# Cross-attention memory loaded once per layer as rows, its transposed form made on TensorE

## The chip, the cores and the metric

The program runs on all eight cores of one Trainium2 chip (trn2). The metric is the device time of the slowest core, in microseconds. Cores 0 to 6 each compute a part of the prompt group, core 7 computes the sample group. All cores run the same instructions on different data and nothing is exchanged between them.

## The reference, cut to what matters

Two layers, model width 2048, 256 prompt tokens, 32 sample tokens, 256 memory tokens. Each layer is a token mixer, a cross-attention into the memory and an MLP, each followed by a layer norm.

```
def cross_attention(x, mem_k, mem_v, wq, wo):
    q = (x @ wq).reshape(B, T, MEM_HEADS, MEM_HEAD_DIM)      # 4 heads of 512
    s = einsum('bqhd,bkhd->bhqk', q, k) * MEM_HEAD_DIM**-0.5
    o = einsum('bhqk,bkhd->bqhd', softmax(s), v)
    return o @ wo
# prompt: mem_k = mem_prompt @ xa_wk[l], mem_v = mem_prompt @ xa_wv[l]
# sample: mem_k, mem_v = cache_mem_k[l], cache_mem_v[l]
```

The kernel folds the key and value projections into the query side: scores are `(q wk^T) mem^T`, and the output is `(p mem) wv`. So the same code serves both groups: on the prompt cores `mem` is the memory and `wk`, `wv` are weights.

## The kernel before

Each core owns 52 rows of activations (`OWN`). Every activation is held as a high and a low fp32r part, side by side as 104 stationary columns (`PAIR`). Weights come from HBM in chunks of 128 x 2048 f32 (1 MB), from the query projection on in pairs (2 MB), into a ring of 12 slots (`RAW`). The order of all chunks is fixed by the class `Plan`: SyncE issues the loads in that order and waits before each for its slots to be used. For each half chunk (128 x 1024) ScalarE writes the high part (`WHIGH`, line 764, a ring of 6 halves) and VectorE the low part (`WLOW`, line 1079). TensorE then runs eight matmuls of 512 columns per chunk (lines 423 and 424). Four chunks make one tile of 512 output columns.

The stage that matters here is the query projection `wq{l}` of layer l: 16 chunks, 4 tiles. After a tile ScalarE copies its sums to `Y` (`evacuate`, line 775), TensorE transposes and adds the two halves behind the first chunk of the next tile (`transpose_tile`, line 440), and ScalarE and VectorE split the result into `QS` (`high`, line 782, and `low`, line 1084). The calls `ahead` put the splits of later chunks between these steps: ScalarE and VectorE execute strictly in the written order. Before tile 0 stands the layer norm `ln{l}0` (`residual`, `normed`), which ends in `XS`. Behind the stage stands `wk{l}`: 16 tiles of one chunk, whose first matmul waits for the last `low` of `wq{l}`.

The memory is loaded twice per layer by GpSimd, in `memory(l)`: as rows into `MEM_V` (2 MB, line 1023) and in transposed form into `MEM_KT` (2 MB, line 1025). `MEM_KT` shares its place with the gains `GB` and so is loaded only when the layer norm is over. It is read by `scores` (line 677), from the fourth tile of `wk{l}` on. `MEM_V` is read by `means` (line 699), from the fourteenth.

Of the kernel before, what the change touches and what calls it, by code (L numbers as in the profile page):

```python
# [44 lines left out]
FOLDING = 3  # L45
# [127 lines left out]
def build(nc, a, o):  # L173
# [230 lines left out]
    def _(pe):  # L404
# [250 lines left out]
        for l in range(DEPTH):  # L655
            if l == 1:
# [10 lines left out]
                    last.then_inc(post_ready, 1)  # L667
                layer("pool", 4, fold_tile, needs=("band", 3))
                normed("ln10")
            layer(f"wq{l}", 4, transpose_tile, needs=(f"ln{l}0", 3))  # L670

            def scores(pair, n, l=l):

                pe.wait_ge(post_used, post[f"wk{l}", 8 * pair + 2 * n + 1] + 1)
                pe.wait_ge(sem("mem_kt_in"), 16 * (l + 1))
                for k in range(4 * n, 4 * n + 4):
                    last = MM(ps[0:PAIR, 4 + pair, 0:NMEM], QLX[pair][:, k, :, :].rearrange("p h n -> p (h n)"),  # L677
                              MEM_KT[:, k, :], start=(k == 0), stop=(k == NK - 1))
                if n == 3:
                    last.then_inc(sem("xa_scores"), 1)  # L680
# [9 lines left out]
            def means(i, l=l):  # L690

                p, pair = post[f"pm{l}", i], i // 4
                free_post(p)
                pe.wait_ge(sem("xa_pt_out"), 2 * l + pair + 1)
                pe.wait_ge(sem("mem_v_in"), 16 * (l + 1))
                for kk in range(4):
                    k = 4 * (i % 4) + kk
                    for m in range(2):
                        last = MM(ps[:, post_bank(p), kk * PAIR:(kk + 1) * PAIR], MEM_V[:, m, k * P:(k + 1) * P],  # L699
                                  PXT[:, m, :], start=(m == 0), stop=(m == 1))  # L700
                last.then_inc(post_ready, 1)
# [48 lines left out]
    def _(act):  # L750
# [172 lines left out]
        for l in range(DEPTH):  # L923
            if l == 1:
                root("ln02")
                for g in range(4):
                    high(post["band", g])
                layer_folded("pool", 4)
                normed("ln10")
            layer_transposed(f"wq{l}", 4, high)  # L930

            def exponentials(pair, l=l):
                act.wait_ge(sem("xa_max"), 2 * l + pair + 1)
                A(SX[0:PAIR, :], ps[0:PAIR, 4 + pair, 0:NMEM], ACT.Exp, scale=XA_SCALE,
                  bias=NEG_PEAK[0:PAIR, pair:pair + 1], accum_out=EXP_SUM[0:PAIR, pair:pair + 1]).then_inc(sem("xa_exp"), 1)

            for i in range(16):
                evacuate(f"wk{l}", i, then=FOLDING)
                if i == 10:
                    exponentials(0)  # L940
                if i in (13, 14):
                    high(post[f"pm{l}", 2 * i - 26])
                    high(post[f"pm{l}", 2 * i - 25])
            exponentials(1)
            for i in range(4):
                evacuate(f"wv{l}", i, then=FOLDING if 0 < i < 3 else 0)
                high(post[f"wv{l}", i])
                if i == 0:
                    for j in range(4, 8):
                        high(post[f"pm{l}", j])  # L950
            layer_folded(f"wo{l}", 4)
            normed(f"ln{l}1")
            for i in range(16):
                evacuate(f"up{l}", i, then=FOLDING if i < 15 else 0)
                squared_relu(post[f"up{l}", i])
                if l == 0 and i + 1 in MEM_BEHIND:
                    q = MEM_BEHIND.index(i + 1)
                    act.wait_ge(sem("mem_in"), 16 * (q + 1))
                    if q:
                        act.wait_ge(*used(chunk["mem_out", 2 * q - 1]))  # L960
                    A(MEM_HIGH[:, :, :], MEM_RAW[:, :, :], ACT.Copy).then_inc(sem("mem_high"), 1)
                if l == 0 and i == MEM_BEHIND[-1] + 1:
                    act.wait_ge(*used(chunk["mem_out", 7]))
                    A(MEM_OUT[:, :, :, :].rearrange("p n m c -> p (n m) c"), ps[:, 4:8, :], ACT.Copy
                      ).then_inc(sem("mem_out"), 1)
            layer_folded(f"down{l}", 4)
# [7 lines left out]
    def _(pool):  # L974
# [45 lines left out]

        def memory(l):

            G.dma_start(MEM_V[:, :, :], a[f"mem_v{l}"]).then_inc(sem("mem_v_in"), 16)
            normalised(f"ln{l}0")
            G.dma_start(MEM_KT[:, :, :], a[f"mem_kt{l}"]).then_inc(sem("mem_kt_in"), 16)
            pool.wait_ge(sem("xa_scores"), 2 * l + 2)
            gains(f"ln{l}1")
            normalised(f"ln{l}1")
            gains(f"ln{l}2")
# [497 lines left out]
def core_arrays(v, core):  # L1527
# [15 lines left out]
    if sample:  # L1543
# [5 lines left out]
         for x in (v["conv_w"][0], v["conv_b"][0])]  # L1549
# [2 lines left out]
    cols = slice(core * D // NCORES, (core + 1) * D // NCORES)  # L1552
    c["w_mem_out"] = in_pairs(np.stack([chunks_of(np.concatenate([v["xa_wk"][l][:, cols], v["xa_wv"][l][:, cols]], 1))
                               for l in range(DEPTH)], 1).reshape(-1, P, CHUNK))
    for l in range(DEPTH):
        k, mv = ((v["cache_mem_k"][l, 0], v["cache_mem_v"][l, 0]) if sample else (v["mem_prompt"][0],) * 2)
        c[f"mem_kt{l}"] = by_feature(k)
        c[f"mem_v{l}"] = mv.reshape(2, P, D).transpose(1, 0, 2)
    c |= position_tables(core, end)
    swap = np.zeros((ROPE, ROPE), np.float32)  # L1560
    swap[np.arange(ROPE), np.arange(ROPE) ^ (ROPE // 2)] = 1.0
# [56 lines left out]
```

## Time and profile before

| | us |
|---|---|
| median of three runs | 1503.6 (1502.84 to 1527.37) |
| profiled execution | 1507.84 |
| its slowest core, first to last instruction | 1506.1 (core 0) |
| its fastest core | 1494.1 (core 7) |
| DVE busy, core 0 | 1215.0 (81%) |
| PE busy, core 0 | 1261.5 (84%) |
| ACT busy, core 0 | 1010.2 (67%) |

The profile shows one execution, and its detail here is that of core 0. Its span is 1.7 us shorter than that execution's own time, and 4.2 us lie between that time and the median. Engines are PE (TensorE matmul), PEld (its weight loads), DVE (VectorE), ACT (ScalarE), POOL (GpSimd), SP (SyncE). A matmul's duration in the trace includes its pipeline, so what a row of matmuls costs is read from the distance between their starts.

### The profile page before, as it was taken

Reading aid. Unit: us, or ns where it says so; the run is one execution under the profiler, and the core shown is the slowest. Engines: PE = TensorE matmul, PEld = TensorE weight load, DVE = VectorE, ACT = ScalarE, POOL = GpSimd, SP = SyncE. Lnnn points to the kernel's source line nnn. Section 1 sums busy time; section 2 is a strip of 40 time slices with the busy share of each in tenths; the row PEclk is TensorE's granted clock in tenths of the full one; section 3 lists DMA queues with packets and bytes.
Section 4 is the critical chain, followed back from the end, with each engine's and each line's share of the span. In section 5 each row is a group of like instructions: output and inputs, shape, how many; then the busy total and the mean of one; then the engine's idle time right before and its main releaser. Section 6 shows DMA issues by size and latency. Waiting matters only on the chain.

```text
span 1506.1 us, 15009 instructions; the slowest of 8 cores (1494.1 to 1506.1 us)
## 1 busy us (share of the span) xinstructions
PE 1261.5 (84%) x5510; PEld 851.1 (57%) x5510; DVE 1215.0 (81%) x1295; ACT 1010.2 (67%) x1213; POOL 84.0 (6%) x92
## 2 busy tenths in 40 slices
PE   5999679899988999878778869999978877777786
PEld 5787446687655766655344446786545544544343
DVE  5867999766997887877777789768999887877777
ACT  4637668766865876766666638767868777766664
POOL 1000300002012000000000030002020000000000
PEclk9999799998777999979999969999989999999998
DMA  9982999998999999999999999997999999999994
GB/s 274 337 303 100 280 331 325 336 335 265 323 335 336 306 334 332 340 331 341 341 346 343 344 333 337 341 324 255 335 341 341 341 340 338 338 338 342 339 341 156
DMA packets 38493, 478.92 MB, mean 318 GB/s; under 512 B 4562, under 2 KB 4690, under 8 KB 6850
## 3 DMA queue, kind: packets, MB, share of 16 engines
q1 hardware_dynamic: 36000, 463.52, 91.6%
q0 software_dynamic: 2160, 14.01, 2.9%
q8 instruction: 44, 0.72, 0.2%
q10 hardware_dynamic: 260, 0.43, 0.1%
q14 instruction: 29, 0.24, 0.0%
HBM read 476.00 MB, written 1.95 MB: 317 GB/s over the span
## 4 chain that ended last, share of the span: by engine, by line
DMA 36%; PE 35%; DVE 22%; ACT 4%; issue 2%; POOL 1%; SPq 1%; DVEq 0%; ACTq 0%
DMA RAW<-in_w_layer 30%; DVE WLOW L1079 16%; PE ps L423 10%; PE ps L424 9%; PE ps L440 3%; ACT WHIGH L764 3%; PE ps L699 2%; DMA RAW<-in_w_pool 2%; PE ps L677 2%; DMA RAW<-in_w_memory 2%; PE ps L509 1%; PE ps L511 1%; PE ps L510 1%; PE ps L484 1%; PE ps L485 1%
## 5 line engine op out<-in xcount | busy, mean ns | idle before, releaser
L1079 DVE TENSOR_TENSOR WLOW<-RAW,WHIGH 128x1024 fp32r<-128x1024 f32 x874 | 1023.6, 1230 | 168.2 <-ACT WHIGH L764 167.6
L764 ACT ACTIVATE WHIGH<-RAW 128x1024 fp32r<-128x1024 f32 x874 | 857.7, 1047 | 240.1 <-DMA RAW<-in_w_layer 197.4
L423 PE MATMUL ps<-WHIGH,QS 128*104 128x512 f32 x720 | 314.7, 437 | 68.0 <-DVE WLOW L1079 56.8
L424 PE MATMUL ps<-WLOW,QS 128*104 128x512 f32 x720 | 297.3, 413 | 0.0
L423 PE MATMUL ps<-WHIGH,HS 128*104 128x512 f32 x512 | 231.4, 452 | 75.9 <-DVE WLOW L1079 73.1
L423 PEld LDWEIGHTS ps<-WHIGH,QS 128*104 128x104 f32 x720 | 128.7, 179 | 167.7 <-DVE WLOW L1079 92.3
L424 PE MATMUL ps<-WLOW,HS 128*104 128x512 f32 x512 | 214.0, 418 | 0.0
L423 PEld LDWEIGHTS ps<-WHIGH,HS 128*104 128x104 f32 x512 | 92.4, 180 | 187.1 <-DVE WLOW L1079 144.4
L424 PEld LDWEIGHTS ps<-WLOW,QS 128*104 128x104 f32 x720 | 129.1, 179 | 36.2
L423 PE MATMUL ps<-WHIGH,XS 128*104 128x512 f32 x304 | 132.7, 436 | 17.7 <-DVE WLOW L1079 12.6
L424 PE MATMUL ps<-WLOW,XS 128*104 128x512 f32 x304 | 126.9, 418 | 0.0
L775 ACT ACTIVATE Y<-ps 104x512 f32<-104x512 f32 x110 | 65.0, 591 | 73.0 <-PE ps L424 72.5
L424 PEld LDWEIGHTS ps<-WLOW,HS 128*104 128x104 f32 x512 | 93.0, 182 | 23.1
L440 PEld LDWEIGHTS ps<-TABLES,Y 104*128 104x128 f32 x672 | 90.3, 199 | 27.1 <-issue 20.4
L440 PE MATMUL ps<-TABLES,Y 104*128 104x52 f32 x672 | 88.6, 276 | 13.6 <-ACT Y L775 13.6
L423 PEld LDWEIGHTS ps<-WHIGH,XS 128*104 128x104 f32 x304 | 55.4, 182 | 59.9 <-DVE WLOW L1079 31.0
L509 PE MATMUL ps<-XW_HIGH,WHIGH 128*128 128x260 f32 (+1 forms) x176 | 52.0, 295 | 16.5 <-DVE WLOW L1084 13.1
L424 PEld LDWEIGHTS ps<-WLOW,XS 128*104 128x104 f32 x304 | 55.6, 183 | 16.4
L1015 POOL PARTITION_BROADCAST GB<-GB x48 | 61.8, 1409 | 35.1 <-DMA GB<-in_ln_gb 35.1
L423 PE MATMUL ps<-WHIGH,PMS 128*104 128x512 f32 x128 | 55.0, 430 | 2.1 <-DVE WLOW L1079 2.0
L424 PE MATMUL ps<-WLOW,PMS 128*104 128x512 f32 x128 | 52.7, 412 | 0.0
L511 PE MATMUL ps<-XW_HIGH,WLOW 128*128 128x260 f32 (+1 forms) x176 | 50.8, 289 | 0.0
(197 smaller groups left out, 918.4 us busy)
## 6 DMA issues: line engine op xcount, KB each, us to landing
RAW<-in_w_layer SPq DMA_DIRECT2D x160, 2048.0 KB, 28.5
RAW<-in_w_memory SPq DMA_DIRECT2D x32, 2048.0 KB, 23.2
RAW<-in_w_first SPq DMA_DIRECT2D x42, 1024.0 KB, 17.6
RAW<-in_w_mem_out SPq DMA_DIRECT2D x4, 2048.0 KB, 19.7
MEM_V<-in_mem_v POOLq DMA_DIRECT2D x2, 2048.0 KB, 16.3
MEM_KT<-in_mem_kt POOLq DMA_DIRECT2D x2, 2048.0 KB, 18.2
RAW<-in_w_pool SPq DMA_DIRECT2D x2, 2048.0 KB, 30.1
XW_RAW<-in_x_window SPq DMA_DIRECT2D x4, 520.0 KB, 10.4
```

The source lines that it names most:

```text
L423: MM(out, x, high, start=(j == 0 and kk == 0), stop=False)
L424: last = MM(out, x, low, start=False, stop=(j == per - 1 and kk == 3))
L440: last = MM(ps[:, post_bank(p), m * OWN:(m + 1) * OWN], Y[0:PAIR, t % 4, m * P:(m + 1) * P], SUM[0:PAIR, :], start=True, stop=True)
L484: MM(out, MEM_HIGH[:, kk, rows], high, start=first, stop=False)
L509: MM(out, high, XW_HIGH[:, k, :], start=(k == 0), stop=False)
L511: last = MM(out, low, XW_HIGH[:, k, :], start=False, stop=(k == NK - 1))
L677: last = MM(ps[0:PAIR, 4 + pair, 0:NMEM], QLX[pair][:, k, :, :].rearrange("p h n -> p (h n)"), MEM_KT[:, k, :], start=(k == 0), stop=(k == ...
L699: last = MM(ps[:, post_bank(p), kk * PAIR:(kk + 1) * PAIR], MEM_V[:, m, k * P:(k + 1) * P], PXT[:, m, :], start=(m == 0), stop=(m == 1))
L764: A(WHIGH[:, high_slot(c1, half), 0:width], RAW[:, raw_slot(c1), half * width:(half + 1) * width], ACT.Copy).then_inc(chunk_high, 1)
L775: A(Y[0:PAIR, t % 4, :], ps[0:PAIR, acc_bank(t), :], ACT.Copy).then_inc(evacuated, 1)
L1015: G.partition_broadcast(GB[0:OWN, m, cols], GB[0:1, m, cols], OWN).then_inc(sem("gains_in"), 1)
L1079: V.tensor_tensor(WLOW[:, raw_slot(c1), cols], RAW[:, raw_slot(c1), cols], WHIGH[:, high_slot(c1, half), 0:width].bitcast(f32), ALU.subtra ...
```

## The change

- `MEM_KT` is not loaded any more. `MEM_V` is loaded at the same place of GpSimd's queue as before, now from one array `mem_rows` for both layers.
- Behind the first chunk of each tile of `wq{l}` TensorE transposes eight blocks of 128 x 128 of `MEM_V` against the identity (32 per layer) into banks 4 to 7, which the layer norm's transposes have left. Before the first of them it waits for `mem_v_in`.
- ScalarE copies the transposed blocks from PSUM to `MEM_KT` in eight copies of 128 x 512 per layer, two behind each `high` of `wq{l}`.
- `scores` waits for these copies instead of a load.
- On core 7 the memory rows are the identity, and the cached keys and values stand in the first 256 rows of the weights `w_memory{l}`, whose size and load are as before.

```diff
-            layer(f"wq{l}", 4, transpose_tile, needs=(f"ln{l}0", 3))
+            def memory_transposes(i, l=l):
+                if i == 0:
+                    pe.wait_ge(sem("mem_v_in"), 16 * (l + 1))
+                for j in (2 * i, 2 * i + 1):
+                    if j >= 4:
+                        pe.wait_ge(sem("mem_kt_out"), 8 * l + j - 3)
+                    for n in range(4):
+                        k, m = 2 * j + n // 2, n % 2
+                        last = nc.tensor.transpose(ps[:, 4 + j % 4, n * P:(n + 1) * P], MEM_V[:, m, k * P:(k + 1) * P], ID[:, :])
+                    last.then_inc(sem("mem_kt_sums"), 1)
+            def wq_behind(i):
+                if i:
+                    transpose_tile(f"wq{l}", i - 1)
+                memory_transposes(i)
+            pe.wait_ge(post_used, post[f"ln{l}0", 3] + 1)
+            for i in range(4):
+                run_tile(f"wq{l}", i, lambda i=i: wq_behind(i))
+            transpose_tile(f"wq{l}", 3)
...
-                pe.wait_ge(sem("mem_kt_in"), 16 * (l + 1))
+                pe.wait_ge(sem("mem_kt_out"), 8 * (l + 1))
...
-            layer_transposed(f"wq{l}", 4, high)
+            def keys_out(j, l=l):
+                act.wait_ge(sem("mem_kt_sums"), 8 * l + j + 1)
+                A(MEM_KT[:, 2 * j:2 * j + 2, :], ps[:, 4 + j % 4, :].rearrange("p (k n) -> p k n", k=2), ACT.Copy
+                  ).then_inc(sem("mem_kt_out"), 1)
+            act.wait_ge(sem("ln_x"), 4 * (LNS.index(f"ln{l}0") + 1))
+            for i in range(4):
+                evacuate(f"wq{l}", i, then=FOLDING if i < 3 else 0)
+                high(post[f"wq{l}", i])
+                keys_out(2 * i)
+                keys_out(2 * i + 1)
...
-            G.dma_start(MEM_V[:, :, :], a[f"mem_v{l}"]).then_inc(sem("mem_v_in"), 16)
-            normalised(f"ln{l}0")
-            G.dma_start(MEM_KT[:, :, :], a[f"mem_kt{l}"]).then_inc(sem("mem_kt_in"), 16)
+            G.dma_start(MEM_V[:, :, :], a["mem_rows"]).then_inc(sem("mem_v_in"), 16)
```

ScalarE, from the splits behind the layer norm to the copy of `wq` tile 1, before. WHIGH are weight splits, Y the copies of sums, QS the high parts:

```order
L764 ACTIVATE WHIGH<-RAW 128x1024 x10
L775 ACTIVATE Y<-ps 104x512
L764 ACTIVATE WHIGH<-RAW 128x1024 x2
L782 ACTIVATE QS<-ps 128x4x52
L764 ACTIVATE WHIGH<-RAW 128x1024 x6
L775 ACTIVATE Y<-ps 104x512
```

The same stretch of ScalarE in the changed kernel:

```order
L783 ACTIVATE WHIGH<-RAW 128x1024 x10
L794 ACTIVATE Y<-ps 104x512
L783 ACTIVATE WHIGH<-RAW 128x1024 x2
L801 ACTIVATE QS<-ps 128x4x52
L951 ACTIVATE MEM_KT<-ps 128x512 x2
L783 ACTIVATE WHIGH<-RAW 128x1024 x6
L794 ACTIVATE Y<-ps 104x512
```

Two copies stand behind each QS step and ahead of six weight splits and the next tile's copy.

TensorE, the end of the first chunk of `wq` tile 0 and the start of the second, before:

```order
L423 MATMUL ps<-WHIGH,XS 104x512 [waits chunk_split]
L424 MATMUL ps<-WLOW,XS 104x512
L423 MATMUL ps<-WHIGH,XS 104x512
L424 MATMUL ps<-WLOW,XS 104x512
L423 MATMUL ps<-WHIGH,XS 104x512 [waits chunk_split]
```

The same place of TensorE in the changed kernel:

```order
L423 MATMUL ps<-WHIGH,XS 104x512 [waits chunk_split]
L424 MATMUL ps<-WLOW,XS 104x512
L423 MATMUL ps<-WHIGH,XS 104x512
L424 MATMUL ps<-WLOW,XS 104x512
L679 MATMUL ps<-TABLES,MEM_V 128x128 [waits mem_v_in]
L679 MATMUL ps<-TABLES,MEM_V 128x128 x7
L423 MATMUL ps<-WHIGH,XS 104x512 [waits chunk_split]
```

Eight transposes and a wait for the load of the rows now stand ahead of the second chunk.

## Rows read from the trace of the kernel before

**Rows 1.** Page, total of what the DMA engines moved.

```profile
DMA packets 38493, 478.92 MB, mean 318 GB/s; under 512 B 4562, under 2 KB 4690, under 8 KB 6850
```

**Rows 2.** Chain of waits, layer 0, `wq` to `wk`: start, us, what.

```profile
241.67 24.89 DMA RAW<-in_w_memory
...
273.02 0.75 PE ps L423
...
278.89 0.36 PE ps L424
```

**Rows 3.** Chain of waits, layer 1, the same stage.

```profile
908.03 13.72 DVE WLOW L1079 x12
...
940.76 6.81 DVE WLOW L1079 x6
...
947.91 0.66 PE ps L423
...
951.55 0.25 PE ps L423
```

**Rows 4.** Instructions of TensorE in order, both layers' `wq`: start, us, what, idle before.

```profile
227.87 0.76 PE L423 MATMUL ps<-WHIGH,XS 128*104 128x512 f32 x1 [0.84 <-DVE XS L1084]
...
907.52 0.75 PE L423 MATMUL ps<-WHIGH,XS 128*104 128x512 f32 x1 [0.84 <-DVE XS L1084]
...
910.81 0.40 PE L423 MATMUL ps<-WHIGH,XS 128*104 128x512 f32 x1
...
923.22 0.48 PE L423 MATMUL ps<-WHIGH,XS 128*104 128x512 f32 x1 [0.21 <-DVE WLOW L1079]
...
943.87 0.39 PE L424 MATMUL ps<-WLOW,XS 128*104 128x512 f32 x1
```

**Rows 5.** Windows before the stall ends: us, busy by engine, PEclk, DMA share, GB/s.

```profile
340.00:370.00 30.00, 29.24 (x148) 23.00 (x149) 17.85 (x22) 16.91 (x22) 7.98 (x9) 0.84 0.83 257
1000.00:1040.00 40.00, 37.09 (x225) 30.11 (x224) 26.29 (x32) 20.44 (x28) 10.22 (x9) 1.00 0.70 247
```

**Rows 6.** Loads of the memory's transposed form: starts, and time to landing.

```profile
L1025 POOL DMA_DIRECT2D MEM_KT<-in_mem_kt x2: 537/542/548, 226.6 to 906.3; - x2
...
DMA to landing us min/median/max: 18.1/18.2/18.2
```

**Rows 7.** Window of `wq` in layer 0: columns as in Rows 5.

```profile
246.00:266.00 20.00, 17.22 (x76) 10.93 (x76) 17.32 (x17) 13.16 (x16) 0.00 (x0) 1.00 1.00 324
```

**Rows 8.** Instructions of ScalarE in order, layer 1, `wq`.

```profile
916.56 0.60 ACT L775 ACTIVATE Y<-ps 104x512 f32<-104x512 f32 x1
917.05 2.00 ACT L764 ACTIVATE WHIGH<-RAW 128x1024 fp32r<-128x1024 f32 x2
919.31 0.34 ACT L782 ACTIVATE QS<-ps 128x208 fp32r<-128x208 f32 x1 [0.26 <-PE ps L440]
...
925.56 0.60 ACT L775 ACTIVATE Y<-ps 104x512 f32<-104x512 f32 x1 [0.23 <-PE ps L424]
...
928.67 0.34 ACT L782 ACTIVATE QS<-ps 128x208 fp32r<-128x208 f32 x1 [0.62 <-PE ps L440]
...
944.30 0.60 ACT L775 ACTIVATE Y<-ps 104x512 f32<-104x512 f32 x1
```

**Rows 9.** TensorE in order near 61 us: transposes of 128 x 97 blocks.

```profile
61.03 1.03 PE L584 MATMUL ps<-TABLES,CKT 128*97 128x128 f32 x8
62.00 0.46 PE L591 MATMUL ps<-TABLES,CQ 52*128 52x52 f32 x4
```

**Rows 10.** Matmuls that read `MEM_V`, in `means`: duration ns min/median/max, first and last start.

```profile
L699 PE MATMUL ps<-PXT,MEM_V x256: 275/275/357, 321.8 to 1034.1; 128*128 128x104 f32 x128
```

**Rows 11.** Loads of `MEM_V`: both, then layer 1's alone with its landing.

```profile
L1023 POOL DMA_DIRECT2D MEM_V<-in_mem_v x2: 572/582/591, 179.7 to 895.8; - x2
...
L1023 POOL DMA_DIRECT2D MEM_V<-in_mem_v x1: 572/572/572, 895.8 to 895.8; - x1
...
DMA to landing us min/median/max: 17.1/17.1/17.1
```

More of the change, by code:

```diff
@@ L694, in means @@
                 pe.wait_ge(sem("xa_pt_out"), 2 * l + pair + 1)
-                pe.wait_ge(sem("mem_v_in"), 16 * (l + 1))
                 for kk in range(4):
@@ L1554, in core_arrays @@
                                for l in range(DEPTH)], 1).reshape(-1, P, CHUNK))
[L1555 to L1558, printed above, removed]
+    mem = np.eye(NMEM, D, dtype=np.float32) if sample else v["mem_prompt"][0]
+    c["mem_rows"] = mem.reshape(2, P, D).transpose(1, 0, 2)
     c |= position_tables(core, end)
@@ L1580 @@
                "pool_scale": v["pool_scale"]}
-    eye = np.eye(D, dtype=np.float32)
+    first_rows = lambda x: np.concatenate([x, np.zeros((D - NMEM, D), np.float32)])
     prompt = {f"w_memory{l}": memory_weights(v["xa_wk"][l], v["xa_wv"][l]) for l in range(DEPTH)}
-    cached = memory_weights(eye, eye)
-    sample = {f"w_memory{l}": cached for l in range(DEPTH)}
+    sample = {f"w_memory{l}": memory_weights(first_rows(v["cache_mem_k"][l, 0]), first_rows(v["cache_mem_v"][l, 0]))
+              for l in range(DEPTH)}
     maps = [{"in_" + n: x for n, x in (shared | (prompt if c < PROMPT_CORES else sample) | core_arrays(v, c)).items()}
```

## Prediction

> **What bounds the kernel now.** I read the page's totals first, to see how large a share of the traffic the removed loads are: 4.19 MB of 478.92 MB [rows 1], or 0.9%. If every byte were on the path, that would be the scale of the result, some 13 us. Next I read the chain of waits in the two stages that the change touches, because a share of the whole says nothing about a stage. The two layers differ there.
>
> In layer 0 the query projection `wq0` starts on TensorE at 227.87 [rows 4] and the next stage, `wk0`, at 273.02 [rows 2]: 45.15 us. Inside lies a DMA piece of 24.89 us, which ends at 266.56: ScalarE cannot write the high parts of the chunks of `wk0` before they land, and its copy of the last sums of `wq0` stands behind those in its queue. So this stage ends by a transfer. In layer 1 the same stage goes from 907.52 [rows 4] to 947.91 [rows 3]: 40.39 us, and its chain is VectorE's weight splits without a break, with no DMA piece. It has nine pieces from 908.03 to 947.87, of which the first and the last of splits are shown. The difference, 45.15 - 40.39 = **4.76 us**, is what data that come late cost in layer 0; 40.39 us is what VectorE needs in either layer.
>
> What follows is the same in both: `wk` and the attention are bound by TensorE, and before they end the ring of 12 slots is full and the DMA engines idle (share 0.83 between 340 and 370, 0.70 between 1000 and 1040) [rows 5]. The stream of weights starts again when TensorE frees slots. So a shift of the start of `wk` goes through to all that comes after, earlier or later, although the long MLP stages behind are fed at the pace of the DMA.
>
> **The load that goes.** `MEM_KT` was issued at 226.6 in layer 0 and landed 18.2 us later at most [rows 6], well ahead of 266.56. It shared the DMA engines with the weights at 324 GB/s and a share of 1.00 [rows 7], so the 2.097 MB delayed all behind them by 2.097/324 = 6.5 us. Without it the pair for `wk0` lands at about 260.1. That is more than the 4.76 us that the stage can lose before VectorE binds as in layer 1, so I count **-4.76 us**. In layer 1 no wait for data is on the path: **0**.
>
> One thing comes with it. In layer 0 TensorE idles several us ahead of 273.02, and the matmuls of `wk0` start at 0.43 us distance, the lower level of the granted clock (1.2 GHz), up to 278.89: 14 of them. In layer 1, with less idle ahead, the lower level ends with the eighth, at 951.55 [rows 2, 3]. The upper level (2.4 GHz) has 0.23 us. Since the new stage should end like that of layer 1, six matmuls win 0.2 us each: **-1.2 us**, in a stretch in which TensorE binds.
>
> **The copies that ScalarE gets.** Eight per layer, each of 128 x 512 from PSUM; the nearest row is the copy of 104 x 512, 0.60 us long, with the next instruction starting 0.49 us after it (916.56 to 917.05) [rows 8]. Behind them in ScalarE's queue wait six weight splits and the next tile's copy of sums, and for these VectorE and TensorE wait. Two of the eight come after the last `high` and delay only splits that `wk` needs late. Six are ahead of the last copy of sums, at 944.30, which starts with no idle before it. What can take them in is ScalarE's own idle time: 0.26, then 0.23 and 0.62 in the tile shown and nearly the same in the next [rows 8], in all 1.9 us. Six times 0.49 is 2.9, so the last copy is 1.0 us late (by whole durations, 3.6 - 1.9 = 1.7 us). From that copy on, all steps to the first matmul of `wk` follow one another. VectorE's own work should not be delayed by it: ScalarE's six splits end by 944.3 and are 0.96 us apart, so the first is ready at 939.4, and VectorE starts on it at 940.76 [rows 3, 8], a cover of 1.4 us.
>
> **The transposes.** 32 per layer. The only blocks of this size that the trace shows being transposed are eight of 128 x 97: they start at 61.03 and the next group at 62.00, 0.121 us each [rows 9]. I take this, since shape, type and instruction are the same: 3.9 us per layer. The bound above is 0.275 us, the duration of a matmul on `MEM_V` [rows 10], as though nothing overlapped; below, nothing at all is not excluded, if they fell into waits. TensorE's slack: from the second chunk's first matmul at 910.81 to the last one's end at 944.1 [rows 4] are 33.3 us, in which it does 120 matmuls at 0.232 us (from 910.81 to 923.22 there are 48 and one `transpose_tile` with practically no gap) and three `transpose_tile` of 0.83: 27.8 + 2.5 = 30.3. The slack is 3.0 us, all of it after 923.22. So 3.9 us of transposes make the stage 0.9 us longer, beside and not on top of ScalarE's 1.0: **+1.0 us** in each layer.
>
> **The wait that is new.** Before, TensorE needed `MEM_V` in the fourteenth tile of `wk`; now it needs it behind the first chunk of `wq`. In layer 0 the load is issued at 179.7 and landed long before 227.87. In layer 1 it is issued at 895.8, behind the gains of `ln10` in GpSimd's queue, and takes 17.1 us: 912.9 [rows 11]. TensorE is through with the first chunk at 910.81 [rows 4]. It stands for **2.1 us**, with the whole weight stream behind it, at a moment when it has no slack; then 2.1 + 3.9 - 3.0 = 3.0 us replace the 1.0 of layer 1. Bounds: 0, if the load lands sooner by 2 us, and 4 if it lands as much later.
>
> **Sum.** Layer 0: -4.76 - 1.2 + 1.0 = -5.0. Layer 1: +3.0. Together **-2.0 us** against the profiled execution, 1506.1 to 1504.1 in span and 1507.84 to 1505.8 in time. The profiled execution was 4.2 us above the median of 1503.6, so the forecast is **1501.6 us**.
>
> **The rivals.**
> *Bytes are the path everywhere.* Then both loads pay: -2 x 6.5 = -12.9, or 1490.7 us. For it: the DMA share is 1.00 in `wq` [rows 7] and most of the kernel. Against it: layer 1's chain has no DMA piece in this stage, and the engines idle later in both [rows 5]. 7%.
> *The transposes do not overlap* (the side that is slower than before). The mechanism: in `wq`, eight transposes behind each first chunk occupy TensorE for their whole durations, it becomes the bound of the stage, and the ring of high parts stops ScalarE and then VectorE. At 0.275 us each they are 8.8 us per layer, 5.8 over the slack. Layer 0: -4.76 - 1.2 + 5.8 = -0.2; layer 1: 5.8 + 2.1 = +7.9; in all +7.7, or 1511.3 us. It turns the sign from 0.154 us per transpose on (64 x 0.154 - 6.0 + 2.1 - 4.76 - 1.2 = 0). Against it: the 0.121 us of [rows 9], beside which stand durations over 0.2 us too. 13%.
> The Trainium skill, in "TensorE: Matmul & The Clock Gate", Part 4: PE-mode transpose, speaks for this rival: it puts a 128 x 128 transpose at about 275 ns in the context of one kernel. By that rule the time would be that of this rival; the trace's distance between starts disagrees.
> *Layer 0 gives nothing back.* If what holds the pair for `wk0` is not the bytes of `MEM_KT` but when slots come free or what the neighbouring core takes, the stage stays at 45.2 us with the new work hidden in its waits, and layer 1 still loses 3.0: 1506.6 us. For it: the load in the chain was issued only at 241.67, when a slot came free. Against it: it then took 24.89 us to land [rows 2], several times its own 6.5 us of transfer, so it queued behind other bytes. 15%.
>
> **How the numbers follow.** The forecast has 60%, the rivals 7, 13 and 15, other things 5. The likeliest case alone reaches from 1497 to 1506: from no wait for `MEM_V` and copies that hide, to 4 us of wait. For 8 in 10 the range takes in the third rival and most of the second, **1495 to 1511**, and leaves out the first. 2% is 30 us, about what a measurement of this kernel can tell from no change; no mechanism here reaches it. Faster by more 2%, slower by more 3%, within it 95%.
>
> **What would show it.** In the changed profile: transposes about 0.12 us apart; in layer 0 from the first matmul of `wq` to the first of `wk` 41 to 42 us, with fewer waits of ScalarE for data; in layer 1 about 43.4 us instead of 40.39, with an idle piece of TensorE near 2 us behind the first chunk that ends by `MEM_V`'s load; the DMA still idle near 360 and 1030. It is wrong if layer 0 stays at 45, if layer 1 stays at 40.4, or if a shift at the start of `wk` does not reach the end.

## The result, and the profile after

The changed kernel takes 1510.53 us (median of 8 runs, 1505.4 to 1515.11), the kernel before 1504.93 us (8 runs on the same chip, 1502.84 to 1527.37). The ratio is 1.0039, with a 95% interval from 1.0027 to 1.0051: 5.9 us slower, give or take 1.8. Within 2%, but on the other side of the forecast.

The profiled execution of the changed kernel took 1510.49 us; its slowest core is core 4 with a span of 1508.7 us, where before it was core 0. All rows of after are of core 4 unless a sentence says otherwise. The time is that of the slowest core, which differs from run to run, so beside it I use a steadier figure below, **the mean of the cores**: the spans of the eight cores averaged, then averaged over the runs. It is given as a difference to the kernel before on the same chip, with a 95% interval. In some executions of any of these kernels the cores of one die run at a lower granted clock and take over 1% longer than the others: ratios and means of the cores leave these out, the medians do not.

The total of the traffic, as in [rows 1], in the changed kernel:

```profile
DMA packets 38205, 474.72 MB, mean 315 GB/s; under 512 B 4530, under 2 KB 4658, under 8 KB 6818
```

The bytes are gone as announced, 4.20 MB less.

**Layer 0.** The chain of waits of the changed kernel from `wq0` to `wk0` (start, us, what), as [rows 2]:

```profile
228.22 0.75 PE ps L423
...
243.21 9.17 DVE WLOW L1106 x8
252.38 0.28 DVE QS L1111
252.67 9.08 DVE WLOW L1106 x8
261.75 0.28 DVE QS L1111
262.04 6.81 DVE WLOW L1106 x6
...
269.18 0.76 PE ps L423
...
272.50 0.23 PE ps L424
```

The DMA piece of 24.89 us is gone, VectorE's splits take its place, and the stage lasts 269.18 - 228.22 = 40.96 us. The lower level of the clock (1.2 GHz, matmuls 0.43 us apart) is over with the eighth matmul of `wk0`, at 272.50, where before 14 ran at it. On the mean of the eight cores the stage went from 44.0 to 41.2 us. The 14 are the most of any core before, the others had 7 to 13. From the first to the sixteenth matmul of `wk0` it is 5.55 us before and 5.08 after in the mean, so the clock gave back 0.5 us and not 1.2.

**Layer 1.** TensorE's instructions in order in the first tile of `wq1`, changed kernel, as [rows 4]:

```profile
901.79 0.75 PE L423 MATMUL ps<-WHIGH,XS 128*104 128x512 f32 x1 [0.84 <-DVE XS L1111]
...
904.90 0.63 PE L424 MATMUL ps<-WLOW,XS 128*104 128x512 f32 x1
907.49 1.97 PE L679 MATMUL ps<-TABLES,MEM_V 128*128 128x128 f32 x8 [1.96 <-DMA MEM_V<-in_mem_rows]
909.11 0.78 PE L423 MATMUL ps<-WHIGH,XS 128*104 128x512 f32 x1
...
910.84 0.40 PE L423 MATMUL ps<-WHIGH,XS 128*104 128x512 f32 x1
...
946.63 0.47 PE L423 MATMUL ps<-WHIGH,QS 128*104 128x512 f32 x1 [1.05 <-DVE QS L1111]
```

The line of the transposes, L679, carries in brackets what TensorE waited for: 1.96 us for the load of the rows. The stage lasts 946.63 - 901.79 = 44.84 us on this core; the eight cores range from 41.5 to 44.8 and have 42.8 us in the mean, against 40.4 before. Their waits for the rows range from 0 to 1.96 us, 0.7 in the mean. Behind the stage the clock gives a part back: on this core `wk1` begins at the upper level, and its first sixteen matmuls take 3.55 us, where on the same core before they took 6.29; in the mean of the cores it is 4.67 against 5.36. The load itself, and TensorE's two groups that read `MEM_V` (columns: duration ns min/median/max, first and last start), as [rows 10, 11]:

```profile
L718 PE MATMUL ps<-PXT,MEM_V x256: 275/275/327, 316.7 to 1030.8; 128*128 128x104 f32 x128
...
L679 PE MATMUL ps<-TABLES,MEM_V x64: 270/273/476, 231.6 to 937.3; 128*128 128x128 f32 x64
L1052 POOL DMA_DIRECT2D MEM_V<-in_mem_rows x2: 574/584/593, 180.1 to 890.1; - x2
...
DMA to landing us min/median/max: 14.0/15.7/17.4
```

How the clock and the DMA stand around the wait, windows of the changed kernel (us, busy by engine, PEclk, DMA share, GB/s):

```profile
900.00:905.00 5.00, 4.16 (x15) 2.78 (x14) 4.14 (x8) 4.36 (x6) 0.00 (x0) 0.50 0.45 156
905.00:908.00 3.00, 1.04 (x5) 0.51 (x4) 3.00 (x4) 2.00 (x3) 0.00 (x0) 0.50 0.05 22
908.00:911.00 3.00, 3.00 (x12) 2.54 (x11) 1.21 (x2) 0.00 (x0) 0.00 (x0) 0.55 0.00 0
```

and of the kernel before, the same core 4:

```profile
898.00:901.00 3.00, 2.75 (x7) 1.93 (x8) 2.43 (x3) 3.00 (x4) 0.00 (x0) 0.50 1.00 350
901.00:904.00 3.00, 3.00 (x9) 2.10 (x8) 3.00 (x4) 2.67 (x4) 0.00 (x0) 0.56 1.04 377
904.00:907.00 3.00, 3.00 (x14) 2.18 (x13) 3.00 (x4) 3.00 (x4) 0.00 (x0) 1.00 0.99 306
```

Two things are to be seen. Before, the granted clock is at its upper level (2.4 GHz) from 904 on, 6 us behind the stage's start; in the changed kernel TensorE stands still from 905.5 to 907.5 and the clock is at the lower level until about 910.8, through all eight transposes. And the DMA engines, full before, are empty: the removed load of layer 1 had lain where they have nothing else to do, since the ring of weights is full and waits for TensorE. After the wait ScalarE's queue has less idle than it needs. Its instructions in tiles 1 to 3 of `wq1`, as [rows 8]:

```profile
915.68 0.60 ACT L794 ACTIVATE Y<-ps 104x512 f32<-104x512 f32 x1 [0.67 <-PE ps L424]
916.17 1.99 ACT L783 ACTIVATE WHIGH<-RAW 128x1024 fp32r<-128x1024 f32 x2
918.36 0.34 ACT L801 ACTIVATE QS<-ps 128x208 fp32r<-128x208 f32 x1 [0.20 <-PE ps L440]
918.60 1.08 ACT L951 ACTIVATE MEM_KT<-ps 128x512 f32<-128x512 f32 x2
919.55 5.81 ACT L783 ACTIVATE WHIGH<-RAW 128x1024 fp32r<-128x1024 f32 x6
925.24 0.61 ACT L794 ACTIVATE Y<-ps 104x512 f32<-104x512 f32 x1
...
943.72 0.65 ACT L794 ACTIVATE Y<-ps 104x512 f32<-104x512 f32 x1
```

Two copies take 1.08 us together, 0.95 to the next instruction, and from 918.60 to the last copy of sums at 943.72 no row shows idle time. Last, the windows of [rows 5] in the changed kernel, where the DMA engines idle ahead of the end of the attention:

```profile
340.00:370.00 30.00, 28.77 (x161) 21.55 (x159) 23.70 (x25) 21.68 (x27) 8.04 (x8) 1.00 0.89 269
1000.00:1040.00 40.00, 37.49 (x225) 29.65 (x224) 26.42 (x32) 23.72 (x32) 9.41 (x9) 1.00 0.85 266
```

**Where the time went.** The first matmul of each stage, mean of the eight cores, from the records of TensorE in the two profiled executions:

| stage | before, us | after, us | difference |
|---|---|---|---|
| `wq0` | 227.8 | 228.3 | +0.5 |
| `wk0` | 271.8 | 269.5 | -2.3 |
| `wo0` | 388.4 | 385.0 | -3.4 |
| MLP of layer 0, up | 438.1 | 434.5 | -3.6 |
| MLP of layer 0, down | 667.1 | 665.7 | -1.4 |
| pool | 874.2 | 873.7 | -0.5 |
| `wq1` | 901.3 | 900.8 | -0.5 |
| `wk1` | 941.7 | 943.6 | +1.9 |
| `wo1` | 1058.3 | 1059.4 | +1.1 |
| MLP of layer 1, down | 1298.1 | 1300.1 | +2.0 |
| end | 1499.7 | 1503.0 | +3.3 |

Layer 0 wins 3.6 us up to its MLP and has 0.5 left behind it; layer 1 loses 2.4 in its stage, has 0.8 of that back at `wo1`, and is later again behind it, 3.3 at the end. These are single executions, so the experiments had to say which of this is the change's.

### The profile page after: what moved, and what is told of

Read it like the earlier page. It is cut to its first block, busy times and chain, and to the rows that moved or that the text cites. A ratio compares the mean times of both kernels' runs of the same rounds, so it can differ in the third digit from the quotient of the medians.

```text
span 1508.7 us, 15151 instructions; the slowest of 8 cores (1494.6 to 1508.7 us)
## 1 busy us (share of the span) xinstructions
PE 1254.7 (83%) x5574; PEld 849.5 (56%) x5574; DVE 1214.3 (80%) x1295; ACT 1015.2 (67%) x1229; POOL 81.2 (5%) x90
## 4 chain that ended last, share of the span: by engine, by line
DMA 36%; PE 31%; DVE 25%; ACT 4%; POOL 2%; issue 2%; SPq 1%; DVEq 0%; ACTq 0%
DMA RAW<-in_w_layer 32%; DVE WLOW L1106 19%; PE ps L423 8%; PE ps L424 7%; ACT WHIGH L783 2%; PE ps L440 2%; PE ps L718 2%; PE ps L697 2%; POOL GB L1044 2%; PE ps L509 1%; DMA MEM_V<-in_mem_rows 1%; PE ps L511 1%; PE ps L510 1%; PE ps L484 1%; PE ps L485 1%
## 5 line engine op out<-in xcount | busy, mean ns | idle before, releaser
L423 PE MATMUL ps<-WHIGH,QS 128*104 128x512 f32 x720 | 311.1, 432 | 74.6 <-DVE WLOW L1106 63.8
L424 PE MATMUL ps<-WLOW,QS 128*104 128x512 f32 x720 | 293.6, 408 | 0.0
L510 PE MATMUL ps<-XW_LOW,WHIGH 128*128 128x260 f32 (+1 forms) x176 | 51.2, 291 | 0.0
```

Of the source, the lines that this page charges most:

```text
L423: MM(out, x, high, start=(j == 0 and kk == 0), stop=False)
L424: last = MM(out, x, low, start=False, stop=(j == per - 1 and kk == 3))
L510: MM(out, high, XW_LOW[:, k, :], start=False, stop=False)
```

## The experiments

Four series, each on one chip, each with runs of the kernel before between them. Sixteen entries: ten new kernels, two of them twice, and the kernel before and the changed kernel twice each.

### Series 1: one layer alone, the load earlier, the bytes put back

`e1_layer0_only`: layer 1 is as before; `e2_layer1_only`: layer 0 is as before. The edit, at each of the places that the change touches (the second with `TURNED = (1,)`):

```diff
+TURNED = (0,)
+            if l in TURNED:
...
                 for i in range(4):
                     run_tile(f"wq{l}", i, lambda i=i: wq_behind(i))
                 transpose_tile(f"wq{l}", 3)
+            else:
+                layer(f"wq{l}", 4, transpose_tile, needs=(f"ln{l}0", 3))
...
+            if l not in TURNED:
+                normalised(f"ln{l}0")
+                G.dma_start(MEM_KT[:, :, :], a["mem_kt"]).then_inc(sem("mem_kt_in"), 16)
```

> The change in layer 0 alone: transposes and copies in wq0, no load of the transposed form there; layer 1 loads it as before. Nothing is left out of the computation. Theory P (the shift at the start of wk0 reaches the end, as predicted): 2 to 4 us faster than before. Theory B (the rival of now: what layer 0 wins at wk0 is given back in the MLP stages of layer 0, which run at the pace of the DMA): the start of wk0 is again 2 to 3 us earlier in the mean of the cores, wq1 starts as before, and the time is within 1 us of before. If the copies and transposes cost in ways that I do not see, it is slower.

> The change in layer 1 alone; layer 0 loads the transposed form as before. Nothing is left out. Both theories: the stage from the first matmul of wq1 to the first of wk1 takes 42 to 45 us instead of 40.4, and the time is 2 to 4 us above before. With theory B it accounts for all of the change's loss (5 us or so); with theory P it costs more than that, since layer 0 pays back: the changed kernel is 5.9 us slower, so this one alone would be 8 us or so slower.

Measured: layer 0 alone 1489.97 us, ratio 0.9993 [0.9962, 1.0025], mean of the cores -0.1 +- 1.5 us. Layer 1 alone 1494.24 us, ratio 1.0019 [0.9975, 1.0063], mean of the cores +1.9 +- 1.3 us. Layer 0 gives nothing, layer 1 costs. And the trace of `e2_layer1_only` shows why layer 0 gives nothing here: with the load of `MEM_KT` in its old place, `wq0` takes 40.4 us on five of the eight cores, 40.9 to 44.1 on the others, 41.2 in the mean, the same 41.2 as in `e1_layer0_only` without the load. With neither the load nor the transposes it takes 40.4 on every core (`e11_no_keys`, series 3). So on this chip the load made the stage 0.8 us late, and the transposes and copies cost the same 0.8: there was next to no lateness to give back.

`e3_early_rows`: the changed kernel, but layer 1's load of the rows stands ahead of the gains of `ln10` in GpSimd's queue.

```diff
+            if l == 0:
+                G.dma_start(MEM_V[:, :, :], a["mem_rows"]).then_inc(sem("mem_v_in"), 16)
-            G.dma_start(MEM_V[:, :, :], a["mem_rows"]).then_inc(sem("mem_v_in"), 16)
...
+        G.dma_start(MEM_V[:, :, :], a["mem_rows"]).then_inc(sem("mem_v_in"), 16)
         gains("ln10")
```

> The changed kernel with one edit: in layer 1 the load of the memory rows stands ahead of the gains of ln10 in GpSimd's queue instead of behind them. Theory: the 2 us wait for the rows behind the first chunk of wq1 goes, and with it the longer stretch at the lower clock that followed it on two cores; the stage takes 41 to 41.5 us instead of 42 to 45, and the time is 2 to 3 us below the changed kernel. Rival (the transposes and the copies cost, not the wait): the stage stays above 42 and the time within 1 us of the changed kernel.

Measured: 1498.13 us, ratio 1.0043 [1.0006, 1.0080], mean of the cores +7.2 +- 1.9. The stage itself got shorter, 893.35 to 934.76 = 41.4 us in the mean against 42.6 in `e2_layer1_only`, but the time did not. What waited for the gains of `ln10` in this kernel, core 0 (us, times):

```profile
  DMA GB<-in_ln_gb: 19.1, 1
...
  PE ps L466: 11.3, 3
```

and in the changed kernel itself, in series 3, core 4:

```profile
  DMA GB<-in_ln_gb: 7.6, 1
...
  PE ps L466: 7.6, 3
```

The small row of the gains queues behind the 2 MB ahead of it, 19.1 us instead of 7.6, and TensorE waits 11.3 us for the layer norm instead of 7.6. From the first matmul of the pool to that of `wq1` it is 29.5 us in the mean of the cores, against 27.2 in `e2_layer1_only`. So the wait changed its place and grew: 2.3 us more ahead of the stage for 1.2 less in it. The rest of the 5.4 us by which this kernel is above `e2_layer1_only` is not explained.

`e4_spare_load`: the changed kernel, and 2 MB per layer loaded again at the old moment, into a place that nothing reads.

```diff
+    SPARE = at("SPARE", [P, 2, D], "BIG", 16384)
...
+                if i == 13 and l in (0, 1):
+                    act.wait_ge(sem("spare_in"), 16 * ((0, 1).index(l) + 1))
...
+            if l in (0, 1):
+                normalised(f"ln{l}0")
+                G.dma_start(SPARE[:, :, :], a["mem_rows"]).then_inc(sem("spare_in"), 16)
```

> The changed kernel with a load of 2 MB per layer put back at the place where the transposed form was loaded, into a place that nothing reads. So against the changed kernel it gives the price of the bytes alone, against before the price of the transposes, copies and the earlier wait. Theory P: the start of wk0 is 2 to 4 us later than in the changed kernel and the time 2 to 4 us above it (1.006 of before). Theory B: wk0 later by the same, the time within 1 us of the changed kernel (1.004 of before). In layer 1 both expect the load to cost nothing, since the DMA engines idle there without it.

Measured: 1500.43 us, ratio 1.0036 [1.0001, 1.0071], mean of the cores +5.3 +- 1.5. Against the sum of the two layers alone (+1.8 +- 2.0) that would be 3.5 us for 4.2 MB, but the changed kernel itself wasn't in this series, and it was 4.7 us above before in series 3. So this run is inconclusive on the price of the bytes; `e11_no_keys` asks it better.

### Series 2: the data of the change

`e6_old_arrays`: the changed kernel reads its rows from one array per layer and keeps the old arrays as inputs. `e7_none_turned`: both forms are loaded and nothing is transposed, but the arrays are shared by the layers and core 7's memory are identity rows, as in the change. `b1_before_again` and `e5_after_again` are the two kernels as they are.

```diff
-            G.dma_start(MEM_V[:, :, :], a["mem_rows"]).then_inc(sem("mem_v_in"), 16)
+            G.dma_start(MEM_V[:, :, :], a[f"mem_v{l}"]).then_inc(sem("mem_v_in"), 16)
```

```diff
+TURNED = ()
```

> The kernel before, unchanged, for a trace on the chip of these experiments. If this chip feeds the weights faster (the median of before is 1493 here, 1505 on the chip of the first comparison), ScalarE has no wait for data in wq0 on most cores, and the stage from the first matmul of wq0 to the first of wk0 takes 40.4 to 41.5 us instead of 42 to 47. That would explain why the change in layer 0 alone gained nothing here. If it takes 43 or more, the gain is there and is given back later (theory B).

> The changed kernel, unchanged, on the chip of these experiments. If the parts add up (layer 0 alone 0.0, layer 1 alone +1.9 us in the mean of the cores), the mean of the cores is 2 to 3 us above before, and the ratio 1.002. If something else is in it, as the kernel with the spare load (+5.3 us) suggests, it is 5 us or so above, ratio 1.003 to 1.005.

> The changed kernel with the four memory arrays of before kept among the inputs (2 MB each); the rows are loaded from one per layer, the transposed ones are not read. Nothing is left out. It tells whether the place of the arrays in HBM has a part: if so, the mean of the cores falls by 2 us or more against the changed kernel; if not, it is the same within 1 us.

> The change's data alone: one array of rows and one of transposed rows for both layers, identity rows and padded weights on core 7, but both forms are loaded as before and no transposes are made. Theory: within 1 us of before, since the same bytes move and the same work is done. If it is 2 us or more above before, the data or their places are part of the change's loss.

Measured (before 1513.54 us over 29 runs): `b1_before_again` 1514.23 in one run; `e5_after_again` 1508.76, ratio 0.9959 [0.9916, 1.0003], mean of the cores -6.3 +- 3.8; `e6_old_arrays` 1510.85, ratio 1.0000 [0.9966, 1.0034], -4.0 +- 2.5; `e7_none_turned` 1510.72, ratio 0.9995 [0.9951, 1.0039], -1.7 +- 2.9. How the arrays are shared and what core 7 reads make no difference that these runs can tell. But this chip is another case: the changed kernel is not slower here. The mean granted clock of the whole execution is 0.864 to 0.880 in the cores of `b1_before_again` against 0.921 to 0.943 in the first profile of before. The changed kernel's cores had more of it (0.909 to 0.947 in the profile of `e5_after_again`), and that goes with its advantage. Among the 24 runs of before in this series the mean of the cores falls by 3.3 us for each 0.01 of granted clock; the runs of `e5_after_again` had 0.922 in the mean against 0.900, which by that alone would be 7 us, against the 6.3 measured. For `e6_old_arrays` (0.915) it would be 5, against 4.0. Whether the change brings the higher clock or the runs happened to have it isn't settled.

### Series 3: the wait for the rows taken away, and the loads taken away

`e8_after_third` is the changed kernel, `e9_layer0_again` the one of series 1. `e10_rows_between` issues layer 1's load between the gains' row and the broadcasts of it:

```diff
-        def gains(ln):
+        def gains(ln, then=None):
...
             pool.wait_ge(sem("gain_row_in"), 16 * (n + 1))
+            if then:
+                then()
...
-        gains("ln10")
+        gains("ln10", then=rows)
```

`e11_no_keys` is the kernel before without the loads of `MEM_KT`; it leaves out the transposed memory, and its scores multiply with the rows instead, so the attention's values are others:

```diff
-                              MEM_KT[:, k, :], start=(k == 0), stop=(k == NK - 1))
+                              MEM_V[:, k // 8, (k % 8) * NMEM:(k % 8 + 1) * NMEM], start=(k == 0), stop=(k == NK - 1))
...
-            normalised(f"ln{l}0")
-            G.dma_start(MEM_KT[:, :, :], a[f"mem_kt{l}"]).then_inc(sem("mem_kt_in"), 16)
```

> The changed kernel as it is, beside the three other kernels of this series on one chip. If layer 1's longer query projection (+2.9 us on the mean of the cores) is all that is left, the mean of the cores comes out 2 to 4 us above that of the kernel before; if the change costs nothing that the chip's own spread does not, within 1 us of it. If a chip that grants a lower clock is drawn, the comparison says little.

> The change in layer 0 alone. Theory (what layer 0 gives back is taken again by the transfers that pace the MLP): the first weights of the key projection stand 2 to 3 us earlier on the mean of the cores and the end within 1 us of the kernel before. Rival (the shift goes through): the end 3 us earlier.

> The changed kernel, with layer 1's load of the memory rows issued behind the row of the layer norm's gains and ahead of the eight broadcasts of that row, so that neither queues behind the other's bytes. Theory (layer 1's query projection waits for the rows, about 2 us, and the clock stays at its lower level behind that wait): its stage falls from 42.6 us to about 41, the layer norm ahead of it keeps its 22.3 us, and the end stands 1.5 to 2.5 us earlier than that of the changed kernel. Rival (ScalarE's sixteen copies set the stage, not the wait): the stage stays at 42.5 us and so does the end.

> The kernel before without the load of the transposed memory in either layer and without any transposes: the scores read the rows in its place, so the scores are other numbers, over the same shapes. Its time is the most that the removed loads can give. Theory (the load is paid in layer 0 up to the MLP alone, and given back there): layer 0's query projection at 40.4 us, and the end at most 1 us earlier than that of the kernel before. Rival (bytes are the path): the end 6 us or more earlier, about half of it in each layer.

Measured, against before with 1501.10 us (33 runs):

| kernel | median, us | ratio | mean of the cores | `wq1`, mean of 8 |
|---|---|---|---|---|
| changed | 1504.36 | 1.0052 [1.0029, 1.0076] | +4.7 +- 1.6 | 42.9 |
| layer 0 alone | 1499.73 | 1.0006 [0.9974, 1.0037] | +0.7 +- 1.5 | 40.4 |
| rows between | 1504.41 | 1.0022 [0.9992, 1.0053] | +2.2 +- 1.3 | 41.9 |
| no loads, no transposes | 1497.45 | 0.9990 [0.9956, 1.0023] | +0.3 +- 1.9 | 40.4 |

By the slowest core the changed kernel and rows between are level here, 1504.36 and 1504.41 (medians of all runs); what follows goes by the mean of the cores. Taking both loads away and putting nothing in their place is worth 0 (+0.3 +- 1.9): that is the most the change could have won on this chip, and it rules out that bytes are the path. Layer 0 is level. All of the loss is layer 1's: 4.7 - 0.7 = 4.0 +- 1.8. Of this the wait for the rows is 4.7 - 2.2 = 2.5 +- 1.7; the stage itself gets 1.0 us shorter without it. TensorE in order in `wq1` of `e10_rows_between`, core 0:

```profile
900.43 0.63 PE L424 MATMUL ps<-WLOW,XS 128*104 128x512 f32 x1
900.86 1.70 PE L679 MATMUL ps<-TABLES,MEM_V 128*128 128x128 f32 x8
902.31 0.48 PE L423 MATMUL ps<-WHIGH,XS 128*104 128x512 f32 x1
902.63 0.40 PE L424 MATMUL ps<-WLOW,XS 128*104 128x512 f32 x1
```

against `e8_after_third`, core 4:

```profile
902.48 0.46 PE L424 MATMUL ps<-WLOW,XS 128*104 128x512 f32 x1
905.16 1.20 PE L679 MATMUL ps<-TABLES,MEM_V 128*128 128x128 f32 x8 [2.23 <-DMA MEM_V<-in_mem_rows]
906.01 0.77 PE L423 MATMUL ps<-WHIGH,XS 128*104 128x512 f32 x1
...
909.14 0.54 PE L424 MATMUL ps<-WLOW,XS 128*104 128x512 f32 x1
909.51 0.40 PE L423 MATMUL ps<-WHIGH,XS 128*104 128x512 f32 x1
```

Without the wait the clock stays at the upper level from 902.31 on. With it, TensorE had reached the upper level at 902.48, stood for 2.23 us, and the eight matmuls behind the transposes run at the lower one again: the wait costs 2.2 us and then eight times 0.2. The other cores of `e8_after_third` agree in the main: the three with a wait over 1 us have stages of 44.3 to 45.0 us, the five with at most 0.5 us have 41.2 to 42.3. What is left in `e10_rows_between`, 1.5 us of the stage, are the copies and the transposes. From the pool to the layer norm's first matmul it is 22.2 us in the mean against 22.4 in `e8_after_third`, and no core waits for the rows, so here the wait is gone and not moved.

### Series 4: does a shift go through?

The prediction took every shift of `wk`'s start through to the end. In the first pair of profiles that of layer 0 wasn't there at the end. So the kernel before got a known delay, once in layer 0 and once in layer 1:

```diff
             layer(f"wq{l}", 4, transpose_tile, needs=(f"ln{l}0", 3))
+            if l == 0:
+                for n in range(52):
+                    nc.tensor.transpose(ps[:, 4, (n % 4) * P:(n % 4 + 1) * P], ID[:, :], ID[:, :])
```

(`e13_delay1` with `l == 1`; `e14_before_look` is the kernel before, `e15_between_again` that of series 3.)

> The kernel before with 52 spare transposes of the identity behind layer 0's query projection: TensorE is held there for about 6.2 us (52 at 0.12 us). Theory (what shifts in layer 0 is levelled by the transfers that pace its MLP): the end moves by less than 3 us, though the value projection starts 6 us later. Rival (a shift goes through to the end, and there was only little lateness to give back): the end moves by 5 to 7 us.

> The same 52 spare transposes behind layer 1's query projection. Theory (in layer 1 a shift goes through): the end moves by 5 to 7 us. If it moves by less than 3 us as well, layer 1's stage is no sufficient cause of the loss.

> The kernel before, for its trace on this chip. If layer 0's query projection takes 44 us or more on the mean of the cores, as in the profile of before, the lateness is there on this chip too; at 40.4 to 41.5 us there is next to nothing for the change to give back in layer 0.

> The changed kernel with layer 1's rows loaded behind the gains' row and ahead of the broadcasts, once more: 1.5 to 3 us above the kernel before on the mean of the cores, if the sixteen copies and the transposes cost 1.5 us in layer 1 and layer 0 gives nothing; level with it if the wait was all.

Measured, against before with 1515.22 us (29 runs): delay in layer 0 1522.33 us, ratio 1.0055 [1.0028, 1.0082], mean of the cores +5.6 +- 3.6; in layer 1 1519.88 us, 1.0044 [1.0024, 1.0063], +6.3 +- 3.0. The stages were 5.4 us longer in both, by the means of the cores (47.0 and 46.0 us against 41.6 and 40.6). The delay, in `e12_delay0`, core 4:

```profile
268.12 1.25 PE L440 MATMUL ps<-TABLES,Y 104*128 104x52 f32 x8 [0.78 <-ACT Y L778]
269.20 7.01 PE L673 MATMUL ps<-TABLES 128*128 128x128 f32 x52
275.95 0.53 PE L423 MATMUL ps<-WHIGH,QS 128*104 128x512 f32 x1
```

So a delay in layer 0 does arrive, and my theory that the transfers of layer 0's MLP level it (less than 3 us at the end) falls: by the ratio it is at least 4.2 us. That it arrives as much as one in layer 1 lies within the intervals and is not shown more closely. This holds for a delay on this chip. An earlier start was not to be had here, because there was little lateness: `wq0` takes 41.6 us in `e14_before_look`, with the load in place. `e15_between_again`: 1510.51 us, 0.9991 [0.9955, 1.0026], -2.7 +- 4.3, so on this chip, too, the changed kernels are not slower.

But the stages of `e15_between_again` say something else. Its `wq0` takes 44.3 to 45.3 us on all eight cores, 44.8 in the mean, without any load of `MEM_KT`; in `e14_before_look`, with that load, it is 41.6. On core 0 the chain of waits from the first matmul of `wq0` to its last is TensorE alone. A piece of it, and a window in it (columns as in [rows 5]):

```profile
243.48 0.99 PE ps L440 x8
244.47 1.07 PE ps L679 x8
...
250.00:260.00 10.00, 10.00 (x47) 7.91 (x47) 9.00 (x10) 9.03 (x13) 0.00 (x0) 0.81 1.00 321
```

At a granted clock of 0.81 the matmuls of 512 columns start 0.26 us apart instead of 0.23, TensorE has no slack in this stage, and the transposes come on top in full, 1.07 us for eight. It is the same on the cores of the second series that had this clock in `wq0`: cores 4 and 5 of `e5_after_again` (45.2 and 45.0 us) and cores 2 and 3 of `e6_old_arrays` (45.2 and 45.1), while the other cores of these two, at the upper level, have 41.0 to 41.8.

Why the lateness is there on the first chip and hardly on these goes with the pace of the DMA ahead of it. Window from 150 to the end of the stage, core 0 of the first profile of before (`wq0` 45.15 us):

```profile
150.00:272.00 122.00, 94.03 (x368) 59.31 (x368) 111.58 (x119) 85.19 (x100) 14.61 (x18) 0.89 0.98 313
```

core 0 of `b1_before_again` (41.3 us), at the lower granted clock of that chip:

```profile
150.00:272.00 122.00, 100.16 (x376) 67.19 (x377) 114.01 (x121) 86.91 (x103) 15.65 (x18) 0.82 0.97 332
```

At the same share of busy time it is 313 against 332 GB/s: over 122 us, 2.3 MB more have landed, more than the load of `MEM_KT` has. In the mean of the cores it is 319 GB/s on the first chip, and 327, 328 and 330 in `e2_layer1_only`, `e14_before_look` and `b1_before_again`; 8 GB/s over 122 us are 1.0 MB, or 3 us of weights. The cores of the first profile alone tell the same: `wq0` takes 47.4 and 45.1 us on the two with 311 and 313 GB/s, 41.8 to 43.6 on the four with 320 to 325. That the slower DMA makes the stage late is read from these pairs; no run changes the pace by itself.

None of the kernels is faster than before by more than its interval where before is at its usual clock; the best of those changed in both layers is rows between, +2.2 +- 1.3.

## Why the prediction was wrong

**The direction failed by one part of the sum: layer 0's -4.76 us for the load, with the -1.2 that came with it.** The profile after shows the stage as forecast (40.96 us on core 4, "41 to 42"; the lower level of the clock ends with the eighth matmul instead of the fourteenth). But what it brings at the end is -0.1 +- 1.5 and +0.7 +- 1.5 us in the two series with layer 0 alone, not -5.0. The 45.15 us were read on one core of one execution. The other cores of it had 41.8 to 47.4, and three further chips have 41.2 to 42.2 in the mean of the cores, over five profiles with the load in place. In the mean of the first chip the lateness was 44.0 - 40.4 = 3.6 us, and the stage got 2.8 shorter. The clock's part, read from core 0 too, was 0.5 us in the mean and not 1.2. How long it stays at the lower level does not follow from the idle time ahead alone: before, with the same 1.8 us of idle ahead of `wk1` on every core, the first sixteen matmuls took 4.88 to 6.29 us. Layer 0 alone was not run on the first chip, so what its 2.8 us were worth at the end there is open. I had the row that could warn: the profiled execution was 4.2 us above the median, and part of what I meant to win may have been just that. This last is argued, not shown.

**Layer 1's +3.0: nearly right in its stage, 2 to 4 us at the end.** Forecast 43.4 us with 2.1 us of wait ending by the load of `MEM_V`; measured 42.8 in the mean, 44.84 with 1.96 us of wait on the core that set the time. At the end it was +1.9 +- 1.3 in series 1 and 4.0 +- 1.8 in series 3. What I left out is the clock: the wait falls where TensorE is just getting to its upper level, and the transposes (eight in 1.62 us from 907.49 to 909.11, forecast 0.97) and the matmuls behind them run at the lower one. The wait was forecast as one number and is a spread over the cores, 0 to 1.96 us.

**The load of layer 1 at 0: right.** It lay where the DMA engines idle otherwise (share 0.05 in its place now), and no more was won by leaving both loads out.

**The transposes at 0.12 us: right at the upper level of the clock, and wrong as a term that mostly hides where the clock is 0.81.** Eight took 0.87 us in the chain of layer 0; `e12_delay0`, at 0.81, has 52 in 6.75, 0.13 each. The slack of 3.0 us was worked out for matmuls 0.23 us apart. On the twelve cores of three profiles that had 0.81 in `wq0` there was none, and the stage took 44.3 to 45.3 us. Each lasts 273 ns in the trace, so the row of durations and the distance between starts say different things of the same instruction, and the path feels the second. The Trainium skill ("TensorE: Matmul & The Clock Gate", Part 4: PE-mode transpose) puts one at about 275 ns; this trace agrees with that as a duration and not as a pace. The second rival, which lived on the 275 ns, names nearly the measured time (1511.3 against 1510.5) by a mechanism that did not occur on that chip: there the whole stage of layer 0 took 41.2 us. On the cores at 0.81 TensorE does bind the stage, as that rival has it, at 0.13 us each. The third rival, layer 0 giving nothing back, comes near in its outcome, but it had the stage staying at 45.2 us.

**Copies and transposes together: about right at the upper level.** +1.0 us forecast in each layer; measured 0.8 in layer 0 (41.2 against the 40.4 of `e11_no_keys`) and 1.5 in layer 1 (`e10_rows_between`, in which only they are left), with +2.2 +- 1.3 at the end for both.

**"A shift of the start of `wk` goes through to the end": held where it was tried.** 5.4 us in, 5.6 +- 3.6 and 6.3 +- 3.0 out. In the profiles of `e12_delay0` and `e14_before_look` themselves 5.3 us at `wk0` are 2.8 at the pool and 0.4 at the end, which single executions can do either way. Against it stands the first pair of profiles, in which 3.1 of 3.6 us are lost between the up projection of layer 0 and the pool. The DMA share is 1.00 there in both kernels. Whether that is one execution's scatter or an effect of this chip stays open: single profiles can't say, and no run here repeats it. So does what makes 1.0039 there of the terms: layer 1 gives 2 to 4 of the 5.9 us, and the rest, if it is more than the interval of 1.8 us, has no name. That on two chips with a low clock the changed kernel is not slower goes with the higher granted clock of its runs; why they had it is open as well.

## What to carry to other kernels

A lateness in one profile is a sample: before a gain is booked on a transfer that comes late, look at the same stage on all cores, since a few per cent in the pace of the DMA decide whether it is late at all. Taking bytes away wins nothing where the engines idle a little later and the ring is full. When a resource is needed earlier than before, price the new wait with what it does to the clock behind it, and move the load behind the small transfer that others wait for, not ahead of it. Work that hides in an engine's slack at one granted clock is paid in full at a lower one: price the slack at both.

## What the runs showed of the hardware

- A small transfer queued behind a large one pays for it: the row of the gains took 19.1 us with 2 MB issued ahead, 7.6 us without.
- The DMA rate of the same window differed between profiles on four chips, 319, 327, 328 and 330 GB/s in the mean of the cores at shares of 0.98 to 0.99 (one execution each, with the same instructions up to there).
- On two chips the granted clock stays between the two levels for whole stages on many cores, 0.81 in this row of `e14_before_look` (core 3), while matmuls of 512 columns start 0.26 us apart instead of 0.23:

```profile
242.00:262.00 20.00, 20.00 (x86) 15.36 (x85) 20.00 (x20) 17.26 (x22) 0.00 (x0) 0.81 1.00 344
```

- 52 transposes in a row, nearly 7 us with no other work, did not lower the clock from its 0.81: the matmuls behind them start 0.26 us apart, as those ahead of them do. Behind a pause of 2.23 us in `e8_after_third`, just after the upper level was reached, eight matmuls from 906.01 on ran at the lower one.
